# Layer 1 queries made channel by token with turned rotary tables, weight pieces two jobs ahead, selections from squared signs

**Profile.** The page is one execution under the profiler, slowest core; times in us unless marked ns, Lnnn a source line. Parts: engine busy times, 40 slices in busy tenths (PEclk is TensorE's granted clock), DMA queues, the critical chain, the costliest instruction groups (busy, mean ns, idle before and its releaser), DMA issues.

```text
span 1291.5 us, 19427 instructions
## 1 busy us (share of the span) xinstructions
PE 1269.8 (98%) x6746; PEld 1089.2 (84%) x6746; DVE 814.7 (63%) x1587; ACT 594.9 (46%) x1173; POOL 509.6 (39%) x690
## 2 busy tenths in 40 slices
PE   9999999999999999999999999999899999999997
PEld 8888889999998888888888887887789998888885
DVE  7444545555556736546888789989878776344233
ACT  8422145454454214213355566684666664134222
POOL 1631044554546633333410523232566657432200
PEclk9999999999999999999999999999999999999999
DMA  6232432121112432322321323243222212431123
GB/s 211 76 114 82 123 114 67 49 74 50 57 33 66 131 98 82 98 72 80 110 67 42 98 85 104 89 128 99 92 82 83 74 43 73 139 106 41 50 65 90
DMA packets 94640, 111.16 MB, mean 86 GB/s; under 512 B 10193, under 2 KB 56529, under 8 KB 94545
## 3 DMA queue, kind: packets, MB, share of 16 engines
q1 hardware_dynamic: 94544, 109.92, 27.6%
HBM read 78.96 MB, written 27.79 MB: 83 GB/s over the span
## 4 chain that ended last, share of the span: by engine, by line
PE 79%; DVE 13%; ACT 5%; issue 2%; POOL 0%; DVEq 0%; POOLq 0%; ACTq 0%
PE psum L2050 22%; PE psum L2051 22%; PE psum L2052 22%; PE psum L2288 5%; ACT psum L1560 4%; DVE gz L1945 3%; PE psum L2272 3%; DVE act_lo L1673 2%; PE psum L2256 2%; DVE p L1681 1%; DVE psum L1682 1%; PE psum L2114 1%; DVE bits_u L1961 1%; DVE cs L2000 1%; DVE bits_u L1953 1%
## 5 line engine op out<-in xcount | busy, mean ns | idle before, releaser
L2050 PE MATMUL psum<-act_hi,ring_lo 128*128 128x512 f32 x640 | 251.6, 393 | 2.6 <-POOL ring_lo L1401 1.6
L2052 PE MATMUL psum<-act_hi,ring_hi 128*128 128x512 f32 x640 | 249.3, 390 | 0.0
L2051 PE MATMUL psum<-act_lo,ring_hi 128*128 128x512 f32 x640 | 249.2, 389 | 0.0
L1398 POOL CAST ring_hi<-raw 128x512 fp32r<-128x512 f32 x120 | 81.6, 680 | 347.6 <-DMA raw<-in_dsa_w_in 176.5
L2050 PE MATMUL psum<-ring_hi,act_lo 128*128 128x512 f32 x432 | 170.0, 394 | 2.2 <-POOL ring_lo L1401 2.2
L2051 PE MATMUL psum<-ring_lo,act_hi 128*128 128x512 f32 x432 | 169.0, 391 | 0.0
L2052 PE MATMUL psum<-ring_hi,act_hi 128*128 128x512 f32 x432 | 168.9, 391 | 0.0
L1401 POOL TENSOR_TENSOR ring_lo<-raw,ring_hi 128x512 fp32r<-128x512 f32 x120 | 161.8, 1348 | 9.7
L1673 DVE TENSOR_TENSOR act_lo<-psum,act_hi 128x512 fp32r<-128x512 f32 (+2 forms) x228 | 124.9, 574 | 57.6 <-ACT act_hi L1463 31.2
L2050 PEld LDWEIGHTS psum<-act_hi,ring_lo 128*128 128x128 f32 x640 | 120.2, 188 | 28.5 <-POOL ring_lo L1401 2.1
L2052 PEld LDWEIGHTS psum<-act_hi,ring_hi 128*128 128x128 f32 x640 | 120.2, 188 | 25.5
(11 more groups left out here) (313 smaller groups left out, 2554.4 us busy)
## 6 DMA issues: line engine op xcount, KB each, us to landing
raw<-in_dsa_w_in SPq DMA_DIRECT2D x48, 256.0 KB, 3.1
gz<-z_scratch SPq DMA_DIRECT2D x16, 512.0 KB, 3.4
raw<-in_ple_w_gate SPq DMA_DIRECT2D x32, 256.0 KB, 3.1
raw<-in_mla_w_in SPq DMA_DIRECT2D x19, 256.0 KB, 3.0
xr<-in_x_t SPq DMA_DIRECT2D x16, 256.0 KB, 6.1
z_scratch<-gz SPq DMA_DIRECT2D x16, 256.0 KB, 2.1
raw<-in_mla_w_out SPq DMA_DIRECT2D x16, 256.0 KB, 3.0
p<-in_x_t SPq DMA_DIRECT2D x16, 256.0 KB, 3.0
```

What stands on the lines that cost most here:

```text
L1398: last = nc.gpsimd.tensor_copy(dst, src[:, c0:c0 + cols])
L2050: nc.tensor.matmul(dst, lhs(1), rhs(0), start=start, stop=False)
L2051: nc.tensor.matmul(dst, lhs(0), rhs(1), start=False, stop=False)
L2052: return nc.tensor.matmul(dst, lhs(0), rhs(0), start=False, stop=stop)
```

**Starting point.**

| what | value |
|---|---|
| median of 3 runs | 1292.39 us |
| profiled execution, its time / its span | 1293.26 us / 1291.5 us |
| TensorE matmul (PE) busy | 1269.8 us, 98% |
| VectorE (DVE) busy | 814.7 us, 63% |
| ScalarE (ACT) busy | 594.9 us, 46% |
| GpSimd (POOL) busy | 509.6 us, 39% |
| TensorE idle, 753 to 836 us (query chunks) | 2.2 us (83.00 less 80.81) |
| TensorE idle, 836 to 900 us (most of the gate chunks) | 1.6 us (64.00 less 62.36) |
| TensorE idle, 900 to 945 us (their end, first head) | 3.7 us (45.00 less 41.27) |
| TensorE idle, 965 to 1061 us (attention) | 0.2 us (96.00 less 95.85) |

**Reference program.**

```python
def dsa_branch(h, pos, w_in, w_out):
    q, k, v, qi, ki, wi, z = jnp.split(h @ w_in, DSA_SPLITS, axis=-1)
    q = rope(q.reshape(B, S, 8, 128), pos)      # half-split rotary, S = 1024
    k = rope(k.reshape(B, S, 2, 128), pos)
    ...
    # in blocks of 128 queries
    score = sum_h(relu(qi @ ki.T * 64**-0.5) * wi * 8**-0.5), causal
    _, idx = lax.top_k(score, 256)              # ties: the lower key first
    s = einsum(q, k[idx]) * 128**-0.5; pr = softmax(s); o = pr @ v[idx]
    ...
    return (o * silu(z)) @ w_out
```

**Patch.** Queries are projected with weights as the stationary side, so that they come out channel by token, head by head. The rotary tables are turned once by eight transposes (`tab_turn`); the two halves of the channels, now partitions, are swapped by two DMAs a job, and the sum is made a job later (`q_add`). A head's queries are loaded as they stand and split without TensorE (`q_split`). Weight pieces are loaded two jobs ahead while query chunks and the first gate chunk run. A third job has two search rounds, and the steps after the search may begin one job earlier. A selection squares the sign of (threshold minus score) on ScalarE and scans that, where it scanned an equality test made by VectorE; the last selection moves from the job of the early scores to the job before.

```diff
-TWO_ROUNDS = (1, 3)
+TWO_ROUNDS = (1, 3, 5)
...
-    def ahead(chunk, job):
+    def ahead(chunk, job, lead=1):
-        for d in ([0, 1] if job == 0 else [job + 1] if job + 1 < KD else []):
+        for d in (range(lead + 1) if job == 0 else [job + lead] if job + lead < KD else []):
             w(chunk, d)
...
-                ahead(next_chunk(lay, i), job)
+                ahead(next_chunk(lay, i), job, 1 + lay)
...
+    add("tab_turn", {"b_full": 2, "tt": 2, "tab_ld": 4}, ring="B", jobs=2, freed=["tt"], scaled=now["scaled"], sc=now["sc"])
...
+    def q_job(i, job):
+        slot = job % 2
+        proj(1, i, job, ["qp"], {"qp": 1, "q_swap%d" % slot: 2}, slot=slot, half=job // 4, m=job % 4,
+             st_before=now["st%d" % slot], added=now["rot"])
+        q_pending.append(dict(slot=slot, head=4 * (i - 3) + job % 4, half=job // 4, qp=now["qp"], swapped=now["q_swap%d" % slot]))
...
     for i in (3, 4):
         for t in range(T):
-            ahead(next_chunk(1, i), t)
+            ahead(next_chunk(1, i), t, 2)
             slot = t % 2
             st = search_begin()
-            rope_job(1, i, t, slot, extra_inc={"st%d" % slot: 1}, base=(i - 3) * CW, st_before=now["st%d" % slot])
+            q_job(i, t)
+            if len(q_pending) > 1:
+                q_add()
             search_end(st)
...
     def q_prep(h, ld):
-        s = None
-        for j in range(2):
-            s = split4("t2", 0, ("t2_ld", ld), dest="qT", slot2=h % 2, j=j)
-        return s.after["lo"], ("b_full", s.after["b_full"])
+        s = add("q_split", {"hi": 1, "lo": 1}, slot=h % 2, ld=ld, free=q_read[h - 2] if h > 1 else idx_read)
+        return s.after["lo"], ("lo", s.after["lo"])
...
-        if not bits and 8 <= k < 14 and after_bits:
+        if not bits and 7 <= k < 14 and after_bits:
             kind, incs, kw = after_bits.pop(0)
             add(kind, incs, **kw)
...
         if k == 14:
             for qb in order[:2]:
                 ps = att["n"] % 3
                 early.append((0, qb, e_step(s_step(1, 0, qb, max(first_q["ready"], k_ready[0]), first=True, mask=mask_made[qb])), ps))
-            kind, incs, kw = after_bits.pop(0)
-            add(kind, incs, **kw)
...
 # ScalarE
                     nc.scalar.activation(side_at(t), score_at(t), ACT.Sign, bias=u_cand.bitcast(F32)[:, i:i + 1],
                                          scale=-1.0, accum_out=cnt[:, i:i + 1]).then_inc(sem["sgn"], 1)
+                    act_e.wait_ge(sem["sgn"], s.after["sgn"])
+                    nc.scalar.activation(order_at(t), side_at(t), ACT.Square).then_inc(sem["apart"], 1)
...
 # VectorE
+                    elif name == "q":
+                        slot, c = n["slot"], n["half"] * CW
+                        dve.wait_ge(sem["a_full"], s.after["a_full"])
...
+                        nc.vector.tensor_tensor(p1[:, slot * CW:(slot + 1) * CW], bank(b), cosT[:, c:c + CW], ALU.mult)
+                        nc.vector.tensor_tensor(q_side(slot), bank(b), sinT[:, c:c + CW], ALU.mult).then_inc(sem["qp"], 1)
...
-                    linked(nc.vector.tensor_scalar(eq, score_at(t), thr, None, ALU.is_equal))
-                    linked(nc.vector.tensor_tensor_scan(order, eq, eq, float(2 * keys - 4 * TOPK), ALU.add, ALU.add))
-                    dve.wait_ge(sem["sgn"], s.after["sgn"])
-                    linked(nc.vector.scalar_tensor_tensor(need[:, i:i + 1], order[:, keys - 1:keys], 0.5, cnt[:, i:i + 1],
-                                                          ALU.mult, ALU.add))
-                    nc.vector.scalar_tensor_tensor(score_at(t), order, need[:, i:i + 1], side_at(t), ALU.is_le,
+                    order = order_at(t)
+                    dve.wait_ge(sem["apart"], s.after["apart"])
+                    linked(nc.vector.tensor_tensor_scan(order, order, minus_one.to_broadcast([P, keys]), float(2 * TOPK - keys),
+                                                        ALU.add, ALU.add))
+                    linked(nc.vector.scalar_tensor_tensor(need[:, i:i + 1], cnt[:, i:i + 1], order[:, keys - 1:keys],
+                                                          minus_half[:, 0:1], ALU.subtract, ALU.mult))
+                    nc.vector.scalar_tensor_tensor(score_at(t), order, need[:, i:i + 1], side_at(t), ALU.is_ge,
                                                    ALU.is_gt).then_inc(sem["found"], 1)
...
+                elif k == "q_add":
+                    at = p1[:, n["slot"] * CW:(n["slot"] + 1) * CW]
...
+                    nc.vector.tensor_tensor(at, at, q_swapped(n["slot"]), ALU.add).then_inc(sem["rot"], 1)
```

More of the change, by code:

```diff
@@ L731, in scale_tables @@
     def scale_tables(half):
-        add("tab", None, half=half, cs=cs.after["cs_ld"], rs=sums_at[half])
+        add("tab", {"scaled": 1}, half=half, cs=cs.after["cs_ld"], rs=sums_at[half])
     rot, qi_ready, stack_read = {}, {}, {}
@@ L789, in plan @@
     read_by["G"] = ("sc", now["sc"])
+    idx_read = ("b_full", now["b_full"])
+    add("tab_turn", {"b_full": 2, "tt": 2, "tab_ld": 4}, ring="B", jobs=2, freed=["tt"], scaled=now["scaled"], sc=now["sc"])
     bits = [31 - i for i in range(32)]
@@ L818, in plan, with q_add @@
             search()
+    q_pending = []
+    def q_job(i, job):
[3 more added lines that the diff above has]
+        q_pending.append(dict(slot=slot, head=4 * (i - 3) + job % 4, half=job // 4, qp=now["qp"], swapped=now["q_swap%d" % slot]))
+    def q_add():
+        kw = q_pending.pop(0)
+        add("q_add", {"rot": 1, "st%d" % kw["slot"]: 1}, **kw)
     for i in (3, 4):
         for t in range(T):
-            ahead(next_chunk(1, i), t)
+            ahead(next_chunk(1, i), t, 2)
             slot = t % 2
             st = search_begin()
-            rope_job(1, i, t, slot, extra_inc={"st%d" % slot: 1}, base=(i - 3) * CW, st_before=now["st%d" % slot])
+            q_job(i, t)
+            if len(q_pending) > 1:
+                q_add()
             search_end(st)
-    q_stored = (now["st0"], now["st1"])
     def t2_load(what, i, reader):
-        return add("t2_load", {"t2_ld": 1}, what=what, i=i, reader=reader, stored=q_stored).after["t2_ld"]
+        return add("t2_load", {"t2_ld": 1}, what=what, i=i, reader=reader, stored=first_q["stored"]).after["t2_ld"]
     def q_prep(h, ld):
-        s = None
-        for j in range(2):
-            s = split4("t2", 0, ("t2_ld", ld), dest="qT", slot2=h % 2, j=j)
-        return s.after["lo"], ("b_full", s.after["b_full"])
+        s = add("q_split", {"hi": 1, "lo": 1}, slot=h % 2, ld=ld, free=q_read[h - 2] if h > 1 else idx_read)
+        return s.after["lo"], ("lo", s.after["lo"])
+    q_read = {}
     first_q = {}
     after_bits = [("last_step", {"thr": 1}, {})]
-    after_bits += [("sel", {"found": 1, "sgn": 1}, {"t": t, "side_free": max(0, j - 1)}) for j, t in enumerate(SELECT)]
+    after_bits += [("sel", {"found": 1, "sgn": 1, "apart": 1}, {"t": t, "side_free": max(0, j - 1)}) for j, t in enumerate(SELECT)]
     k_ready, v_ready, early, p0_stored = {}, {}, [], []
@@ L848, in z_extra @@
     def z_extra(k):
+        if k == 0:
+            q_add()
+            first_q["stored"] = (now["st0"], now["st1"])
+            first_q["ld"] = t2_load("q", 0, t2_free)
+            first_q["k0"] = add("k0_load", {"k0_ld": 1}, stored=first_q["stored"]).after["k0_ld"]
         if k in TWO_ROUNDS:
             search()
-        if not bits and 8 <= k < 14 and after_bits:
+        if not bits and 7 <= k < 14 and after_bits:
             kind, incs, kw = after_bits.pop(0)
@@ L856, in z_extra @@
         if k == 10:
[L857 removed]
+            first_q["ready"], rd = q_prep(0, first_q["ld"])
             first_q["v_ld"] = t2_load("v", 0, rd)
@@ L860, in z_extra @@
             for j in range(2):
-                k_ready[0] = split4("p1", 0, ("k0_ld", k0.after["k0_ld"]), dest="kT", g=0, j=j).after["lo"]
+                k_ready[0] = split4("p1", 0, ("k0_ld", first_q["k0"]), dest="kT", g=0, j=j).after["lo"]
         if k == 13:
@@ L913, in plan @@
                               mask=mask_made[qb])
+                q_read[h] = ("a_full", now["a_full"])
                 if i == 3 and pv:
@@ L1112, in v1_all, with tiles_of, q_side, q_swapped @@
             return act[part][:, 6 * S:8 * S].rearrange("p (a b) -> p a b", b=S)[:, :, g * CW:(g + 1) * CW]
+        cosT, sinT = xr[:, 36 * P:44 * P], xr[:, 44 * P:52 * P]
+        turned_tab = xr[:, 52 * P:60 * P]
+        def tiles_of(table, odd):
+            return table.rearrange("p (t c) -> p t c", c=P)[:, odd::2, :]
+        def q_side(slot):
+            return turned_tab[:, slot * CW:(slot + 1) * CW]
+        def q_swapped(slot):
+            return p0[:, slot * CW:(slot + 1) * CW]
         def mask_first(t):
@@ L1297, in _ @@
                                  gate_rows(s)).then_inc(sem["z_st%d" % n["slot"]], 16)
-                elif k == "proj" and n["name"] in ("q", "kv"):
+                elif k == "proj" and n["name"] == "kv":
                     sp.wait_ge(sem["rot"], s.after["rot"])
```

(68 more changed lines are left out.)

25 lines of the change are left out of this document (14 added, 11 removed).

**Estimate beforehand.** TensorE, busy 98% of the span, was taken as the bound. 10.5 us later, 6.1 won in the heads and about 1 after the early scores made 3.4 us slower: 1295 us, range 1283 to 1303.

**After the run.** Change in run time: +2.3%.

The changed kernel takes 1321.61 us (median of 4 runs, 1319.95 to 1323.76) against 1292.31 us before (median of 4): 2.3% slower, ratio 1.0228 with a 95% interval of 1.021 to 1.0246. The forecast was 1295 us, 1283 to 1303: the direction came out, the size did not.

The account below looks back on a forecast made before the run.

Parts of the forecast that it names:

- Selections make the gate multiply later, and TensorE cannot pass it.: Last gate multiply before the early scores: about 10.5 us later than 916.09 us, with TensorE held because banks are taken.
- some 15 us: Six selection jobs: VectorE stands still through SiLU, sign and square, 2.0 to 3.2 us a job, against about 4 saved.
- the rival that VectorE's slack hides the handoffs: Selections: VectorE's slack hides the handoffs, so transposes and both waits are won, 1281 us; chance of faster 0.33.
- Two weight pieces ahead win nothing here.: Chunk starts: TensorE's wait for GpSimd's low weight halves ends, but its 3.8 us end in the gate multiply wait.
- 6.1 us of TensorE work goes, all of it where TensorE sets the pace.: Layer 1 attention heads: transposes go for eight heads, eight come for the tables; 7 × 0.87 = 6.1 us won.
- about 1: After the early scores: about 1 us won.

Follow-up runs that it names:

- The kernel with every repair: Changed kernel with sign and square one selection ahead, old selection schedule, cosine product left in PSUM, later heads' query split in the sixth block: 1302.19 us.

**Why the forecast had the direction and not the size.**

The 29.3 us have two main causes of about the same size. The first, 12.3 us, is one handoff. ScalarE comes to a selection's sign and square only behind the SiLU of the gate job, which waits for VectorE's multiply, and VectorE then waits for the square: in one job of 6.79 us it stands still 2.7 us, while TensorE's job takes 5.4 us. With sign and square issued one selection earlier and nothing else altered the kernel took 1309.29 us instead of 1321.61. The second, 14.1 us, is the new query path: with the old one put back as well the kernel took 1295.16 us. It makes VectorE late in the query chunks, and it makes a head of the attention longer although TensorE has less to do in it. The last 2 to 3 us belong to the rest of the change (1293.45 us with the schedule of the selections put back too). By place, 20.3 us of the 28.2 us of span arise before the last gate multiply, where VectorE falls behind TensorE, and 7.9 us in the heads.

Point by point:

- **Selections make the gate multiply later, and TensorE cannot pass it.** Right in mechanism, and nearly in size where it was alone: forecast was that the multiply which the early scores wait for, at 916.09 us in the old kernel, comes 10.5 us later, and in the old kernel with the new selections and their schedule alone it came 11.5 us later (927.60 us). That kernel took 14.6 us longer in all. VectorE stood still 1.9 to 2.9 us in each of the six jobs of the changed kernel, 14.3 us together; the forecast had some 15 us, from 2.0 to 3.2 us a job, although its parts add up to 2.8 us at most. So the rival that VectorE's slack hides the handoffs (1281 us) is out. Two things were not in the sum. In the changed kernel the multiply came 18.3 us later (934.43 us), because VectorE brought some 7 us of lateness along. And TensorE's pause of 12.6 us brought its granted clock down to 0.50, the 1.2 GHz level, so that it went on at half speed until about 939 us; ten matmuls then started 0.43 us apart instead of 0.23 us, which is some 2 us by estimate.
- **Two weight pieces ahead win nothing here.** Right: the forecast said that the wait for the weight halves ends and its 3.8 us turn up in the wait for the multiply. Alone in the old kernel the edit took 1293.92 us against 1292.86, with the weight waits gone and the wait for the multiply grown from 1.8 to 4.5 us. In the changed kernel itself the weight waits did not end (4.2 us).
- **The step that failed: "6.1 us of TensorE work goes, all of it where TensorE sets the pace."** A head of the attention went from 18.57 to 19.57 us. The six later heads and the first together took 7.9 us more, where 7.1 us less were forecast (6.1 and about 1): 15 us of the error of 26.6 us (1321.61 less 1295), a part of them at the lower clock. Most of the rest is the 20.3 us at the last gate multiply, where 10.5 us were forecast. TensorE, busy 98% of the span and idle for 0.2 us of 96 us of attention, was taken to set the pace there alone. It set it only just. A chain through GpSimd's weight piece and normalisation and VectorE's reductions stood right behind: with the subtraction of the new query split almost removed, a head takes 18.55 us, as with the transposes, and TensorE is busy 17.9 us of it and waits 0.6 us for a normalisation. With the weight piece moved as well it is 18.35 us. So of the 0.87 us of transposes 0.0 to 0.2 us came back as time. That the transposes had filled a time in which TensorE would have waited anyway is the likely reading; ScalarE's 1024-wide copy, which stayed in both runs, was not tested.
- **What the split costs in the transposes' place was put at nothing.** Before, the split of transposed queries read PSUM in two halves that ScalarE and VectorE took in turn. Now it is one copy and one subtraction of 1024 columns, the latter with both operands in SBUF. While it runs, GpSimd's normalisation of 256 columns takes 1.53 us instead of 0.48, and the reduction of the next block stands behind it in VectorE's queue. Both seem to count: the head that has no weight piece ahead of the normalisation, which then takes 0.48 us, lost 0.46 us (18.56 to 19.02 us), and the others lost 1.0 us. Moving the weight piece to a later block (1323.14 us) ended the long normalisation and won nothing, since the piece then stood ahead of another one. Cutting the subtraction to 32 columns won 8.8 us by the medians and 1.0 us a head; moving the split to a later block won 0.7 us a head.
- **The query chunks were taken as unchanged; they cost about 5 us.** The two multiplies and a sum are no more VectorE time than before on paper (2.05 us a job with an undisturbed sum of 0.68 us, 2.2 us before), but the sum has both operands in SBUF and meets GpSimd's weight subtraction: a search comparison of 6 columns took 693 ns in the mean instead of 357, the sum 875 ns, and a job 5.66 us in the mean instead of 5.31. VectorE came out of them 8.0 us later than before; of its lateness at the last gate multiply 5.0 us went when the old query path was put back, with the signs issued early in both kernels. With one operand of the sum left in PSUM, 5.2 us came back (up to 1.9 us of this may be the wait for a row's store, which the edit also moved).

The profiled spans add up: 20.3 us to the last gate multiply (13.1 by the handoff, 5.0 by the query path, 2.2 by the rest of the change), 2.5 us in the first head, part of which ran at the lower clock, 5.4 us in six heads. What stays open: how much of the 12.3 us that the handoff cost is pause and how much lower clock (the clock fell to 0.50 with the signs ahead as well), and what all limits a head at 18.35 us.

**What to carry to other kernels.**

An engine that is busy 99% of a stretch is not shown to set its pace alone: work taken from it is a gain only as far as the next chain behind it, so look at what ran in the shadow of the removed work and how closely it fitted. When two engines share one in-order list of jobs, a helper's operation that stands behind a step which waits for the other engine becomes a handoff in every job; issue it one job ahead (here worth 12.3 us). Before a PSUM operand of a VectorE operation is replaced by an SBUF one, look at what GpSimd does at that moment.

**What was not expected of the hardware.**

- A VectorE operation on 6 columns took 1.25 us when GpSimd's subtraction of two SBUF operands was running, and 0.23 us in the same place of the kernel with one operand of the sum before it left in PSUM, where GpSimd's began just after. The mean over the query chunks went from 693 to 338 ns. GpSimd's own subtraction took 1.77 us in the first case and 1.30 us in the second.
- GpSimd's normalisation of 256 columns took 1.53 us where it ran beside the whole of VectorE's 1024-wide subtraction of SBUF operands, 0.48 us without it.
- The kernel with every repair ran at 1294.44 us once and at 1300 to 1304 us four times, with mean granted clocks of 0.997 and 0.992 to 0.993. Only the first was traced, so why is not shown.
